# A gMLP and GLA decoder step: the first weight slab split by rows, and early x loads gated on weights

### What is the reference?

```python
def trunk(x, ...):                       # DEPTH = 2, D_MODEL = 1024
    for i in range(DEPTH):
        h = rms_norm(x, norm_g[i, 0])
        if i % 2 == 0:
            m, vr = spatial_gate_mixer(h, ...)     # layer 0
        else:
            m, S = gla_mixer(h, ...)               # layer 1
        x = x + rms_norm(m, norm_g[i, 1])
        h = rms_norm(x, norm_g[i, 2])
        x = x + rms_norm(swiglu(h, ffn_w13[i], ffn_w2[i]), norm_g[i, 3])

def spatial_gate_mixer(x, w_in, ln_g, ln_b, w_s, b_s, w_out):
    z = gelu(x @ w_in)                   # (tokens, 1024) @ (1024, 4096)
    u, v = split(z, 2)                   # 2048 columns each
    v = layer_norm(v, ln_g, ln_b)
    mixed = einsum(w_s (masked), v) + b_s
    return (u * mixed) @ w_out, v[last chunk]
```

### What was edited?

The two halves of slab 0 are the row blocks 0 to 3 and 4 to 7, at all 512 columns, in place of columns 0 to 255 and 256 to 511 at all rows. The half units of tiles 0 and 1 accordingly do 4 matmuls of 512 columns in place of 8 of 256, into one accumulation. The order of the first units on TensorE is another: both tiles' first halves stand before both second halves, and two later transposes move by a place. VectorE does `ev` of tiles 1 and 2 before `in1` of the next tile. On SyncE, the loads of x tiles 2 and 3 wait for the first half of slab 0, that of tile 4 for the whole of slab 0, and those from tile 5 on for slab 1; the former wait, of tile 4 for the landing of tile 3, goes.

```diff
--- before.py
+++ after.py
@@ -365,9 +365,8 @@
                 else:
                     e.wait_ge(*landed_slab[0].at(0))
                 e.wait_ge(*v_ev.at((1, t)))
-                c = slice(0, 512) if half is None else slice(256 * half, 256 * half + 256)
-                for kc in range(8):
-                    x = e.matmul(ps(b)[:, c], hT[:, kc, tcols(t)], slot(nb)[:, kc, c], start=kc == 0, stop=kc == 7)
+                for kc in range(8) if half is None else range(4 * half, 4 * half + 4):
+                    x = e.matmul(ps(b), hT[:, kc, tcols(t)], slot(nb)[:, kc, :], start=kc == 0, stop=kc == 7)
                 if half != 0:
                     x.then_inc(*mm.up(("v", nb, t)))
 
@@ -377,16 +376,16 @@
             n1(0)
             v_unit(0, 0, 0)
             n1(1)
+            v_unit(1, 0, 0)
             v_unit(0, 0, 1)
-            v_unit(1, 0, 0)
+            v_unit(1, 0, 1)
             n1(2)
-            v_unit(1, 0, 1)
             v_unit(2, 0)
             n1(3)
             v_unit(3, 0)
             v_unit(0, 1)
+            v_unit(1, 1)
             n1(4)
-            v_unit(1, 1)
             v_unit(2, 1)
             n1(5)
             v_unit(3, 1)
@@ -1290,9 +1289,12 @@
             in1(1, 1)
             hb1(1)
             for t in range(1, 16):
+                if t < 3:
+                    ev(1, t)
                 if t + 1 < 16:
                     in1(1, t + 1)
-                ev(1, t)
+                if t >= 3:
+                    ev(1, t)
                 if t + 1 < 16:
                     hb1(t + 1)
                 if t == 6:
@@ -1693,8 +1695,8 @@
                 src = wmap[name][li][r0:r0 + nkc * 128, c0:c0 + w].rearrange("(kc p) n -> p kc n", p=128)
                 dst = (slotsk if w == 1024 else slots)[i % NSLOT]
                 if i == 0:
-                    e.dma_start(out=dst[:, :, 0:256], in_=src[:, :, 0:256]).then_inc(*landed_half.up("half", 16))
-                    e.dma_start(out=dst[:, :, 256:512], in_=src[:, :, 256:512]).then_inc(*landed_slab[0].up(0, 16))
+                    e.dma_start(out=dst[:, 0:4, :], in_=src[:, 0:4, :]).then_inc(*landed_half.up("half", 16))
+                    e.dma_start(out=dst[:, 4:8, :], in_=src[:, 4:8, :]).then_inc(*landed_slab[0].up(0, 16))
                     return
                 e.dma_start(out=dst[:, 0:nkc, 0:w], in_=src).then_inc(*landed_slab[i % NSLOT].up(i, 16))
 
@@ -1986,9 +1988,14 @@
                 if s_ != 8:
                     e.wait_ge(*a_hb.at((s_, t)))
 
+
             for t in range(8):
+                if t == 2:
+                    e.wait_ge(*landed_half.at("half"))
                 if t == 4:
-                    e.wait_ge(*landed_x[3].at((1, 3)))
+                    e.wait_ge(*landed_slab[0].at(0))
+                if t == 5:
+                    e.wait_ge(*landed_slab[1].at(1))
                 load_x(1, t)
             for t in range(8, 16):
                 e.wait_ge(*a_hb.at((1, t - 8)))
```

### What does the profiler show before the change?

One profiled execution on the slowest core, in us unless ns is written; L12 is line 12 of the kernel. 1 busy time (PEld: TensorE's weight loads), 2 busy tenths in 40 slices (PEclk: granted clock), 3 DMA queues, 4 the chain that ended last, 5 costly groups with the idle time before them and its releaser, 6 DMA issues.

```text
span 1716.6 us, 29205 instructions; the slowest of 8 cores (1709.9 to 1716.6 us)
## 1 busy us (share of the span) xinstructions
PE 1632.7 (95%) x9982; PEld 895.0 (52%) x9982; DVE 694.2 (40%) x1241; ACT 530.2 (31%) x984; POOL 238.3 (14%) x351
## 2 busy tenths in 40 slices
PE   3899999999999999999988999998999999999998
PEld 2444665544555555544435555555556555555443
DVE  2667755555222222134423566666552222222222
ACT  2433332444111111133333555555341111111111
POOL 1123100112000000111112222223310000000000
PEclk7999999999999999999989999999999999999999
DMA  8592843344622211442393133336675202201332
GB/s 191 119 132 38 155 96 50 124 141 127 105 37 38 50 18 33 65 119 102 111 162 111 63 107 114 112 100 161 128 160 84 38 1 50 50 13 54 108 110 100
DMA packets 96783, 157.75 MB, mean 92 GB/s; under 512 B 7586, under 2 KB 67268, under 8 KB 96644
## 3 DMA queue, kind: packets, MB, share of 16 engines
q0 software_dynamic: 51792, 55.94, 21.8%
q1 hardware_dynamic: 44704, 99.89, 17.8%
q10 hardware_dynamic: 148, 0.05, 0.0%
HBM read 168.09 MB, written 43.71 MB: 123 GB/s over the span
## 4 chain that ended last, share of the span: by engine, by line
PE 87%; ACT 4%; DVE 3%; issue 3%; DMA 2%; POOL 1%; ACTq 0%; DVEq 0%; POOLq 0%
PE ps L531 18%; PE ps L536 18%; PE ps L474 11%; PE ps L478 10%; PE ps L434 7%; PE ps L656 6%; PE ps L370 6%; PE ps L642 3%; DMA slot<-sg_w_in 2%; PE ps L329 1%; PE ps L582 1%; ACT hb L909 1%; DVE ps L1214 1%; PE ps L440 1%; DVE xb L1239 1%
## 5 line engine op out<-in xcount | busy, mean ns | idle before, releaser
L531 PE MATMUL ps<-hT,slot 128*128 128x512 bf16 (+2 forms) x1760 | 343.1, 338 | 1.0 <-DVE hT L1214 0.8
L536 PE MATMUL ps<-hT,slot 128*128 128x512 bf16 (+2 forms) x1760 | 343.1, 338 | 0.0
L1214 DVE TENSOR_TENSOR gh<-gh,ps 128x512 bf16<-128x512 bf16 (+2 forms) x220 | 128.5, 585 | 456.7 <-PE ps L536 449.9
L1013 ACT ACTIVATE gh<-ps 128x512 bf16<-128x512 f32 (+2 forms) x220 | 112.8, 514 | 470.3 <-PE ps L531 470.3
L536 PEld LDWEIGHTS ps<-hT,slot 128*128 128x128 bf16 x1760 | 172.1, 98 | 135.0
L531 PEld LDWEIGHTS ps<-hT,slot 128*128 128x128 bf16 x1760 | 171.5, 98 | 134.3 <-issue 1.6
L1703 POOL TENSOR_TENSOR stat<-stat,mhalf 128x1 f32<-128x1 f32 (+1 forms) x170 | 104.2, 619 | 735.2 <-DVE stat L1226 320.4
L474 PE MATMUL ps<-slotk,gh 128*128 128x512 bf16 x638 | 142.5, 379 | 0.0
L478 PE MATMUL ps<-slotk,gh 128*128 128x512 bf16 x638 | 142.4, 379 | 0.0
L370 PE MATMUL ps<-slot,hT 128*128 128x512 bf16 (+1 forms) x528 | 118.3, 383 | 22.8 <-DMA slot<-sg_w_in 20.7
L656 PE MATMUL ps<-slot,hT 128*128 128x512 bf16 x512 | 125.2, 394 | 5.8 <-DVE Sst L1498 2.1
(11 more groups left out here) (221 smaller groups left out, 1660.6 us busy)
## 6 DMA issues: line engine op xcount, KB each, us to landing
xb<-xr SPq DMA_DIRECT2D x47, 512.0 KB, 3.9
xr<-xb SPq DMA_DIRECT2D x42, 512.0 KB, 3.0
slot<-ffn_w POOLq DMA_DIRECT2D x20, 1024.0 KB, 15.6
slotk<-ffn_w POOLq DMA_DIRECT2D x10, 1024.0 KB, 10.8
Sch<-st_in SPq DMA_DIRECT2D x16, 512.0 KB, 5.8
sts<-Sch SPq DMA_DIRECT2D x16, 512.0 KB, 3.5
yp<-xb SPq DMA_DIRECT2D x16, 512.0 KB, 2.6
xb<-xp SPq DMA_DIRECT2D x15, 512.0 KB, 3.6
```

Source lines behind the costliest of these rows:

```text
L531: x = e.matmul(ps(b, n), slot(base + 2 * jj)[:, kc, fs], hT[:, kc, c0:c0 + n], start=kc == 0, stop=kc == 7)
L536: x = e.matmul(ps(b, n), slot(base + 2 * jj + 1)[:, kc, fs], hT[:, kc, c0:c0 + n], start=kc == 0, stop=kc == 7)
L1013: e.activation(out=gh[:, f, c0:c0 + n], in_=ps(bank["fa", li, f, c], n), func=AF.Silu).then_inc(*a_silu.up(("f", li, f, c)))
L1214: return e.tensor_tensor(out=out, in0=a, in1=b, op=op)
```

### How fast was the old version?

| | before |
|---|---|
| time, median of 3 runs | 1719.25 us (1718.59 to 1721.4) |
| the profiled execution | 1718.22 us |
| its span on the slowest core (core 6) | 1716.6 us |
| spans of the 8 cores | 1709.9 to 1716.6 us |
| granted TensorE clock, mean by core | 0.982 to 0.985 |
| TensorE matmul busy | 1632.7 us, 95% of the span |
| VectorE busy | 694.2 us, 40% |
| ScalarE busy | 530.2 us, 31% |
| share of the DMA in the chain that ended last | 2% |

### What happened to the run time?

The kernel needs nearly the same time, 0.41% less.

| | before | changed |
|---|---|---|
| time, median | 1719.86 us (6 runs) | 1713.18 us (6 runs) |
| ratio | | 0.9959, 95% interval 0.9945 to 0.9973 |
| span of the profiled execution | 1716.6 us | 1710.7 us |
| slab 1, issue to landing, by core | 35.7 to 41.6 us | 23.5 to 25.0 us |

The change made the kernel faster by 6.7 us at these medians.

A forecast was written before the change was run, and what follows sets the result against it. Waiting for weights, slowed by x tiles sharing the DMA engines, was taken to bound the start; slab 1 landing 19 to 23 us earlier, less a 2 to 4 us stall, nets about 17 us: 1702 us, range 1696 to 1710 us.

The forecast's parts named there:

- a stall on tile 5: TensorE, transposes of tile 5 after three units of slab 1: its load, issued only after slab 1, costs 2 to 4 us.
- an earlier landing of slab 1 goes to the end nearly whole: TensorE from slab 1's start at 46.91 us: matmuls follow almost without a gap, so nearly all the 19 to 23 us counts.
- tile 3 hangs on tile 4's load: Start of the kernel: tile 3 now also depends on the load of tile 4; noted without a size.
- The landing of slab 1: Weight loads at the start: with five x tiles ahead, slab 1 lands at about 24 to 28 us, 19 to 23 us earlier.
- The price per packet of weights: Weight queue, slab 0: 96 ns for each of about 1000 fewer packets, at most 6 us of 16 engines.
- Halves by rows: Loads of slab 0: half as many packets save at most 6 us of 16 engines, perhaps 3 since each is twice as large.
- this wait: VectorE: the 2.57 us wait of the kernel before stays.

### Why was the prediction wrong in size?

The forecast was 1702 us, 17 us faster, from this chain of reasons: slab 1 lands 19 to 23 us earlier; TensorE then runs without a gap; 2 to 4 us go to a stall on tile 5. Measured were 1713.18 us, 6.7 us faster (ratio 0.9959, 0.9945 to 0.9973). The direction and the reason for the earlier landing were right; what the landing is worth was not.

**The main cause of the measured outcome**: weights came in early, and x tile 2, held back for them, took over the wait. In the changed kernel slab 1 landed at 29.7 us, 17.0 us earlier than before, but came into use only at 41.4 us, 5.5 us earlier than before; the spans differ by 5.9 us. Tile 2's load was issued at 14.14 us, after the first half of slab 0, and landed at 26.2 us; from there its norm, transposes and eviction to 31.97 us, its unit, and the same for tile 3, stand in TensorE's order ahead of the first unit of slab 1. With the wait of tiles 2 and 3 taken away the kernel took 1708.81 us, with the wait made longer 1714.33 us, against 1712.55 us of the changed kernel on the same chip. So the held tiles are shown to cost 3.7 us; that is part of the shortfall of about 10 us, and the rest is read from the traces below.

**The step that failed** is that, because matmuls follow almost without a gap after the first use of slab 1, "an earlier landing of slab 1 goes to the end nearly whole". That holds only while nothing else is unfinished when slab 1 comes. In the kernel before, tiles 0 to 3 were through with slab 0 when it came, but only just: TensorE had been idle for 2.56 us when it began with slab 1 at 46.91 us, so with everything ahead unchanged an earlier slab 1 could close that gap and little more. The rest had to come from the work ahead. Once slab 1 came 17.0 us earlier, that preparation was not done, and it became the path: 15.2 us from the landing of tile 2 to the first use of slab 1. The prediction gave a price to tile 5, which is loaded behind slab 1 (2 to 4 us; the wait for its `hb` was 0.41 us), and none to tiles 2 and 3, which are loaded behind the first half. It only noted that tile 3 hangs on tile 4's load.

**The landing of slab 1** was forecast at 24 to 28 us and measured at 29.7 us: right in kind, 17.0 in place of 19 to 23 us. The price per packet of weights, 96 ns, was the mean of the kernel before, in which two thirds of the packets are of half slabs by columns. With rows, packets are fewer and longer: in the stretch 14.1 to 26.2 us of the changed kernel they took 69.4% of 194 engine-us for 967 packets, 139 ns each:

```profile
q0 software_dynamic: 967, 0.97, 69.4%
q1 hardware_dynamic: 365, 1.35, 31.3%
...
xs<-xp SPq DMA_DIRECT2D x3, 512.0 KB, 12.0
```

The same rows show why tile 2 took 12 us: in this stretch 365 packets of x went beside 967 of weights, and tiles 2, 3 and 4 were all asked for in it; the two shares add up to the whole of the 16 engines. The Trainium skill ("DMA: Bandwidth & Descriptors", section "Queues, rings and completion order") says that each DMA engine goes round the queues that have work, a whole packet of several descriptors at a time. The 365 and 967 packets agree with it in so far as both queues were served in this stretch; no run here shows in what portions.

**Halves by rows** were priced at 3 to 6 us of DMA. The queue of weights fell by 1.7 us of 16 engines in the first 60 us; with the old x loads kept, the halves by rows and the new order of units made the longest of four cores 4.6 us faster; with halves by columns kept, the new waits and the new order of units made it 5.9 us faster. The two overlap: the whole change gained 7.5 and 8.0 us on two other chips.

**The granted clock** was left out of the sum. Before, the units of tiles 2 and 3 with slab 0 took 1.89 us each, at a granted clock of 1.00. In the changed kernel they came after 5.17 us of idleness and two further waits of 1.48 us, and took 3.57 and 3.5 us, at 0.50 from 31.97 to 35.50 us and 0.52 from 37.90 to 41.30 us: the lower of the two levels, 1.2 GHz. The mean granted clock of each stretch of the changed kernel (the number ahead of the DMA share; us, then busy time and instructions of each engine):

```profile
14.00:30.00 16.00, 7.75 (x30) 3.25 (x31) 2.80 (x4) 3.69 (x7) 0.55 (x1) 0.71 0.84 167
30.00:46.00 16.00, 13.04 (x58) 5.81 (x57) 4.67 (x8) 4.96 (x10) 3.66 (x10) 0.65 0.84 263
```

The stretch of 30 to 46 us in the kernel before:

```profile
30.00:46.00 16.00, 9.35 (x56) 5.71 (x56) 4.14 (x7) 5.50 (x10) 3.44 (x10) 0.79 0.78 248
```

In this stretch it was 0.65, and 0.79 before. The lower level is part of what the wait on tile 2 cost, some 3.3 us for the two units. In return the first unit of slab 1, which took 3.42 us at the lower level before, ran at the upper one (granted clock 0.53 from 46.91 to 50.30 us before, 1.00 from 41.40 to 44.80 us in the changed kernel).

The clock took some of the lead back later. Ahead of tile 8's transposes TensorE was idle for 2.58 us, and for 2.57 us in the kernel before. The transposes and the next 16 matmuls then took 5.6 us in the changed kernel (granted clock 0.50 from 61.84 to 62.80 us) and 4.1 us in the kernel before (1.00 from 68.65 to 72.70 us), so a lead of 6.8 us became 5.3 us. The prediction took this wait to stay as it was, without the clock after it. Why the clock fell after the same idleness in one kernel and not in the other, no run here shows.

**What is open**: with the loads of tiles 2 and 3 issued at the start the kernel gained 11.7 us, not 17. Slab 1 came into use at 36.6 us there, 10.3 us earlier than before, and the whole of slab 0 landed at 22.6 us, against 32.9 us before: as far as one trace shows, the gain then follows slab 0 and not slab 1. The chain names x tile 4, issued when slab 0 had landed (22.67 us, 7.73 us long), and the eviction of tile 3 that waits behind its statistics on VectorE; the prediction had noted that tie and given it no price. That was read from the trace and not tried. The new order of units on TensorE and of `ev` on VectorE was in every experiment, so its own share of the gain is not known.

### What carries over to other kernels?

When a load that ends the wait is brought forward at the cost of others, work out when the others arrive and what stands behind them in each engine's order, up to the first use of the early one: here 17.0 us of earlier landing was worth 5.5 us at the first use. The idle time just ahead of that use, 2.56 us here, was nearly all that this load cost by itself; to gain more, the work ahead has to move too. Hold back what is needed after the awaited load, not what is needed before it: the loads of tiles 5 and up could wait for weights, those of tiles 2 and 3 could not. Letting 1 MB of x go ahead of the weights did not make slab 1 late (24.2 to 26.3 us from issue to landing by core, against 23.7 to 26.7 us on the same chip) and brought 3.7 us.

### What did the runs show of the hardware?

A load of 512 KB that was issued while up to 1.5 MB of weights (counted as written) stood in the other queue took 12 us, though the tile's own packets, 128 of about 166 ns, would need 1.3 us if 16 engines took nothing else: the engines were busy with both queues and with three tiles at once. The time from issue to landing of slab 1 differed between cores by 5.9 us before (35.7 to 41.6 us) and by 1.5 us in the changed kernel, 3.0 us on another chip. Before, core 7 with 35.7 us had the shortest span, 1709.9 us, and core 6 with 41.6 us the longest, 1716.6 us; as the slowest core sets the time, the spread itself had a price. The clock fell to the lower level after 2.58 us of idleness in the changed kernel (0.50) and stayed at the upper one after 2.57 us at the same place in the kernel before (1.00).
